# Attention keys in two 128-partition tiles of two heads each, read 64 partitions at a time, in place of four zero-padded tiles

## The diff under test

The keys of two heads now share one 128-partition tile: head 2p on partitions 0 to 63, head 2p+1 on 64 to 127. The tile is half as large, needs no zeros, and VectorE writes a pair of heads in one instruction of 128 partitions. The clearing of the keys by GpSimd and the waits on it are gone. A score matmul takes 64 partitions of the key tile as weights and the same 64 partitions of `qT` as moving data. The bias matmul, the value matmuls and the scores against the sample's cached keys (`kcz`, still zero-padded) stay at 128 partitions.

```diff
-    khal = sb("khal", [128, 4, 128], BF16)
+    khal = sb("khal", [128, 2, 128], BF16)
...
-    kz = carve(18432, [4, TMAX], BF16)
+    kT = carve(18432, [2, TMAX], BF16)
...
     def kv_of(st, t, g):
         if t < 0:
-            return khal[:, g, :], vhal[:, g, :]
-        return kz[:, g, t * 128:(t + 1) * 128], va[:, t, g, :]
+            lo = 64 * (g % 2)
+            return khal[lo:lo + 64, g // 2, :], vhal[:, g, :]
+        lo = 64 * (g % 2)
+        return kT[lo:lo + 64, g // 2, t * 128:(t + 1) * 128], va[:, t, g, :]
...
                 if first(("kv", st)):
-                    pe.wait_ge(kvi, 2 + 3 * st)
+                    pe.wait_ge(kvi, 1 + 2 * st)
...
-                        ins = pe.matmul(out[:, o:o + 128], kv_of(st, t - 1 + kt, g)[0], qT[:, c, t * 128:(t + 1) * 128], start=False, stop=(hl == 1 and kt == 1))
+                        ins = pe.matmul(out[:, o:o + 128], kv_of(st, t - 1 + kt, g)[0], qT[64 * (g % 2):64 * (g % 2) + 64, c, t * 128:(t + 1) * 128], start=False, stop=(hl == 1 and kt == 1))
...
-                    ins = pe.matmul(out[:].rearrange("p (h q) -> p h q", h=4), kz[:, g, t * 128:(t + 1) * 128], qT[:, c0:c0 + 4, t * 128:(t + 1) * 128], start=False, stop=True)
+                    ins = pe.matmul(out[:].rearrange("p (h q) -> p h q", h=4), kv_of(st, t, g)[0], qT[64 * (g % 2):64 * (g % 2) + 64, c0:c0 + 4, t * 128:(t + 1) * 128], start=False, stop=True)
...
-                if kind == "kp" and p0 == 0 and gi == 0:
-                    dve.wait_ge(kvi, 2 + 3 * sj)
                 dve.wait_ge(rhs_, RH[s])
...
-                    for half in range(2):
-                        lo, hi = 64 * half, 64 * half + 64
-                        g = 2 * p + half
-                        o = khal[lo:hi, g, :] if gi == "h" else kz[lo:hi, g, t0:t0 + n]
-                        ins = dve.scalar_tensor_tensor(o, x[lo:hi, :], cnt[lo:hi, CN_QK + 1:CN_QK + 2], ri[lo:hi, :], ALU.mult, ALU.mult)
+                    o = khal[:, p, :] if gi == "h" else kT[:, p, t0:t0 + n]
+                    ins = dve.scalar_tensor_tensor(o, x, cnt[:, CN_QK + 1:CN_QK + 2], ri, ALU.mult, ALU.mult)
...
-                dve.tensor_copy(khal[:], kz[:, :, TP - 128:TP]).then_inc(halos, 1)
+                dve.tensor_copy(khal[:], kT[:, :, TP - 128:TP]).then_inc(halos, 1)
...
-                pool.memset(kz, 0.0).then_inc(kvi, 1)
                 pool.memset(va[:, :, :, 64:65], 1.0).then_inc(kvi, 1)
```

More of the change, by code:

```diff
@@ L1411, in load_block @@
                     pool.dma_start(out=kcz, in_=ckz.rearrange("p b g k -> p b (g k)")).then_inc(kcl, 16)
-                    pool.wait_ge(kvi, 5)
+                    pool.wait_ge(kvi, 3)
                     for b4 in range(4):
```

## The program it belongs to

```python
q = qkv[..., :N_HEADS * HEAD_DIM].reshape(B, T, N_KV_HEADS, GQA_GROUP, HEAD_DIM)    # 4 x 4 heads of 64
k = qkv[..., N_HEADS * HEAD_DIM:(N_HEADS + N_KV_HEADS) * HEAD_DIM].reshape(B, T, N_KV_HEADS, HEAD_DIM)
q = rms_norm(q, q_g)
k = rms_norm(k, k_g)
...
s = jnp.einsum('bnqkgd,bnskd->bnkgqs', q, k, preferred_element_type=jnp.float32)   # contraction over 64
s = s * (HEAD_DIM ** -0.5)
s = s - alibi_slopes()[:, :, None, None] * dist[None, None]
...
return jnp.einsum('bnkgqs,bnskd->bnqkgd', probs.astype(v.dtype), v)
```

## Baseline

| | before |
|---|---|
| time, median of 3 runs | 2101.57 us (2100.06 to 2104.17) |
| profiled execution: time, span of the slowest core | 2100.02 us, 2099.0 us |
| spans of the 8 cores | 2084.0 to 2099.0 us |
| TensorE busy (matmul) | 1973.2 us, 94% |
| TensorE weight loads busy | 1010.2 us, 48% |
| VectorE busy | 859.1 us, 41% |
| ScalarE busy | 750.0 us, 36% |
| GpSimd busy | 258.5 us, 12% |
| chain that ended last | TensorE 82%, VectorE 5%, ScalarE 4%, DMA 4%, issue 4%, GpSimd 1% |

### One profiled run, no edit

One profiled execution on the slowest core, in us unless ns is written; L12 is line 12 of the kernel. 1 busy time (PEld: TensorE's weight loads), 2 busy tenths in 40 slices (PEclk: granted clock), 3 DMA queues, 4 the chain that ended last, 5 costly groups with the idle time before them and its releaser, 6 DMA issues.

```text
span 2099.0 us, 34464 instructions; the slowest of 8 cores (2084.0 to 2099.0 us)
## 1 busy us (share of the span) xinstructions
PE 1973.2 (94%) x11764; PEld 1010.2 (48%) x11764; DVE 859.1 (41%) x1744; ACT 750.0 (36%) x1505; POOL 258.5 (12%) x329
## 2 busy tenths in 40 slices
PE   6799999989999999998688999998899999999998
PEld 2454444436554444443255555554565555555554
DVE  3344432364563143226344343226646641343136
ACT  5475320253332333014466533115534322432014
POOL 2112002100001200122201200120000002100110
PEclk9899999999999999999799999999899999999999
DMA  8623443334343644348503334231544325433312
GB/s 178 125 42 61 81 80 60 57 55 82 70 74 68 100 74 73 66 69 201 118 4 69 61 61 79 53 56 31 100 79 91 61 47 95 76 67 61 66 26 91
DMA packets 39233, 157.86 MB, mean 75 GB/s; under 512 B 6280, under 2 KB 10888, under 8 KB 28552
## 3 DMA queue, kind: packets, MB, share of 16 engines
q0 software_dynamic: 22784, 129.05, 35.4%
q1 hardware_dynamic: 16280, 26.60, 4.3%
HBM read 273.66 MB, written 11.80 MB: 136 GB/s over the span
## 4 chain that ended last, share of the span: by engine, by line
PE 82%; DVE 5%; DMA 4%; issue 4%; ACT 4%; POOL 1%; SPq 0%; DVEq 0%; ACTq 0%; POOLq 0%
PE pb L994 22%; PE pb L1004 22%; PE pb L1058 9%; PE pb L1028 8%; PE pb L1036 8%; PE pb L878 3%; DMA yT<-hT 3%; PE pb L1020 2%; PE pb L984 2%; DVE nT L1246 2%; PE pb L906 1%; PE pb L1047 1%; PE pb L914 1%; DMA hT<-xT 1%; PE pb L893 1%
## 5 line engine op out<-in xcount | busy, mean ns | idle before, releaser
L994 PE MATMUL pb<-nT,wr 128*128 128x512 bf16 (+1 forms) x2560 | 472.1, 347 | 0.0
L1004 PE MATMUL pb<-arena,wr 128*128 128x512 bf16 (+1 forms) x2560 | 471.9, 347 | 0.0
L1004 PEld LDWEIGHTS pb<-arena,wr 128*128 128x128 bf16 x2560 | 229.1, 98 | 241.6
L994 PEld LDWEIGHTS pb<-nT,wr 128*128 128x128 bf16 x2560 | 229.1, 98 | 241.3
L1317 DVE TENSOR_TENSOR arena<-ad 128x512 bf16<-128x512 f32 x320 | 191.8, 616 | 283.6 <-ACT ad L1190 283.5
L1190 ACT ACTIVATE ad<-pb 128x512 f32<-128x512 f32 x320 | 163.8, 532 | 299.3 <-PE pb L994 297.7
L1074 ACT ACTIVATE sq<-hT 128x512 bf16<-128x512 f32 (+1 forms) x188 | 105.5, 561 | 372.1 <-DVE hT L1328 349.8
L1036 PE MATMUL pb<-nT,wr 128*128 128x512 bf16 (+1 forms) x960 | 194.8, 350 | 6.2 <-ACT arena L1218 6.2
L1028 PE MATMUL pb<-wr,nT 128*128 128x384 bf16 x1088 | 183.6, 331 | 4.9 <-DVE nT L1246 4.8
L1326 DVE TENSOR_TENSOR tp<-pb,rstd 128x512 f32<-128x512 f32 (+1 forms) x80 | 48.9, 611 | 340.1 <-PE pb L1004 339.9
L1058 PE MATMUL pb<-arena,wr 128*128 128x512 bf16 (+1 forms) x960 | 180.3, 351 | 2.1 <-DVE tp L1374 2.1
(11 more groups left out here) (128 smaller groups left out, 1760.8 us busy)
## 6 DMA issues: line engine op xcount, KB each, us to landing
wr<-w POOLq DMA_DIRECT2D x64, 1024.0 KB, 8.8
wr<-w_v POOLq DMA_DIRECT2D x16, 768.0 KB, 7.1
wr<-w_u POOLq DMA_DIRECT2D x16, 768.0 KB, 6.8
wr<-w_x POOLq DMA_DIRECT2D x16, 768.0 KB, 7.0
hT<-xT SPq DMA_DIRECT2D x32, 256.0 KB, 6.9
wr<-w_g POOLq DMA_DIRECT2D x8, 1024.0 KB, 8.8
yT<-hT SPq DMA_DIRECT2D x32, 256.0 KB, 3.2
wr<-w_q POOLq DMA_DIRECT2D x4, 1024.0 KB, 14.5
```

What stands on the lines that cost most here:

```text
L994: ins = pe.matmul(out[:, 0:n], w[:, kc, f % 4 * 128:(f % 4 + 1) * 128], nT[:, kc, t0:t0 + n], start=(kc == 0), stop=(kc == 7))
L1004: ins = pe.matmul(out[:, 0:n], w[:, f, :], hid[:, f, t0:t0 + n], start=(f == 0), stop=(f == 31))
```

## Timing with the edit

The kernel now needs 0.8% more time.

| | before | after |
|---|---|---|
| time, median | 2101.57 us | 2118.34 us |
| ratio after / before, 95% interval | | 1.008 (1.0066 to 1.0094) |
| spans of the 8 cores | 2084.0 to 2099.0 us | 2106.4 to 2117.3 us |
| TensorE busy (matmul), slowest core | 1973.2 us | 2009.7 us |
| VectorE busy | 859.1 us | 850.6 us |

The change made the kernel 16.8 us slower. VectorE and GpSimd have less to do, ScalarE about the same (750.0 us busy before, 753.9 after); TensorE has the same 11764 matmuls. Some executions of every kernel are slow, with the cores of one die at a lower clock: the times in this document are medians of all executions unless single ones are given, the ratios are of the undisturbed ones alone, and the medians of those give the same differences within 0.5 us.

What follows compares the result with a forecast made beforehand. The prediction took TensorE to bound the kernel, busy 60.8 of 72 us in attention merged with projections. It summed 2101.6 + 24 (row changes) - 4 (shorter eviction waits) = 2122 us, range 2095 to 2148.

Steps and rivals of the forecast that it cites:

- The cause it named: In attention's 128 score steps, rows in use change 128 to 64 behind the bias matmul and back behind four scores, costing TensorE time.
- The size of that term, 24 us: Loss at the row changes of the 128 score steps: somewhat over half of a 41 us bound, taken as 24 us.
- the 0.16 us by which neighbours overlap: Overlap at both borders of a score step; if the array must empty, up to 0.32 us a step is lost, 41 us.
- The gain from the evictions: Twelve of 24 key evictions go, about 7 us of VectorE; worth time only where TensorE waits, about 4 us.
- some six waits of TensorE: Waits for key evictions in both stages, each to gain 0.7 to 1.4 us, about 4 us in all.
- GpSimd's clearing: GpSimd's clearing of the keys was said to lie off the path; no time was given for it.
- The strongest way to the other side: Rows change for free, overlap stays, only shorter evictions count: 2097 us; no chance of its own, any faster result 0.21.

## Afterwards

### Why the prediction was right

The direction and the range held (2118.3 us in 2095 to 2148), and the forecast of 20 us more was near the 16.8 measured. That the sum came so close is partly luck: both of its terms were too small, and the errors have opposite signs. The matmul part cost 28 us where 24 were forecast, the packing gave back 7.5 where 4 were. Its terms, one by one:

1. **The cause it named is the main cause.** The prediction said that TensorE loses time wherever the rows in use change from 128 to 64, behind the bias matmul of each of the 128 score steps, and back, behind its four scores. With nothing but the score matmuls cut to 64 partitions, zeros and evictions left as they were, the kernel took 2127.1 us against 2098.9, 28 us more. In the traces the first score starts 312 ns behind the bias matmul instead of 216, and the matmul behind the last score 148 ns instead of 56; with 10 ns between the first two scores that is 198 ns a step, 25.3 us for 128 steps. The other neighbours inside a group of 64-row scores keep their 56 ns. With two steps issued as one, so two bias matmuls and then eight scores, there are half as many changes of rows and the same matmuls, and the change cost 4.4 us instead of 16.8.

2. **The size of that term, 24 us, was near, by a guess.** The prediction took the 0.16 us by which neighbours overlap as lost at both borders, 41 us in all, if the array has to empty first, and then "somewhat over half" of it; no row stood behind that share. What is lost at 2.4 GHz is 96 and 92 ns; at 1.2 GHz it is about 137 ns. That the array has to empty is not shown. The score starts 0.31 us behind a bias matmul that is drawn with 0.38 us, so no wait for its full drawn end shows; but drawn ends of matmuls are modelled. The first weight load of the scores used to start with the bias matmul, and starts 308 ns behind it now, 4 ns ahead of its own matmul. A weight load is about as long as the loss (94 to 98 ns), but the loss lies ahead of the load and not in it, so the equal size explains nothing. Whether the load is held until the array is partly empty, or for another reason, stays open. The Trainium skill, page "TensorEngine Tiling (Array Packing)", section "Key Properties", says that changing the tiling mode drains TensorE. The trace agrees that a change costs, 92 to 96 ns; it doesn't show what the engine does in that time.

3. **The gain from the evictions was set too low.** The prediction gave it 4 us, for 0.7 to 1.4 us in each of some six waits of TensorE; its own figures allow 4.2 to 8.4. With packed keys and one eviction for two heads, but matmuls still on 128 partitions, the kernel took 2091.5 us against 2098.9: 7.5 us less. One 128-partition eviction of 512 columns lasts 0.75 us like one of 64 partitions, so each pair is ready 0.75 us earlier. There were ten such waits and not six, 19.2 us in both stages (mean of eight cores); they fell to 13.2 us with the packing alone and to 12.0 in the changed kernel. Beside them the time at 1.2 GHz in attention fell, from 58.4 to 46.5 us with the packing alone.

4. **A term was missing: the clock.** In attention the cores spent 80.2 us at 1.2 GHz instead of 58.4 (mean of eight). It rose with the borders: by 39 us with the 64-row matmuls alone, by 21.8 with the whole change, by 11.5 where the borders were halved. The distance between the same two matmuls is up to twice as long at that level (427 for 216 ns, 107 for 56), so 21.8 us more of it cost at most 10.9 us, an estimate. What it did cost wasn't separated: the borders at 2.4 GHz, 25.3 us, less the 7.3 us of shorter waits for the key evictions are 18.0 us, and attention grew by 18.8. So all that the clock cost beyond some 1 us must have been taken up by other waits of TensorE that became shorter.

5. **GpSimd's clearing was off the path,** as said: no engine waited for it, its busy time fell by 7.9 us, and the part of the kernel outside attention takes 1743.1 us before and 1743.2 after.

The strongest way to the other side, rows changing for free and only the evictions counting (2097 us), is what the run with the packing alone shows: 2091.5 us, 7.5 under its base. It failed as a forecast because the change of rows isn't free.

### What to carry to other kernels

Where TensorE sets the time and its matmuls are short, zero-padding a contraction of 64 to 128 partitions can be the faster form: it costs no matmul time (56 ns from start to start either way), and it keeps the neighbours' row count, while each change between 128 and 64 rows cost 92 to 96 ns here. Count the changes in the issue order, and group the 64-row matmuls; in a group, let both halves of the array have work if the kernel allows it (tried here with four matmuls of each half and a PSUM bank for each half, in a kernel that leaves out the second four scores of its own key head). Judge a packed layout apart from the matmul that reads it: here the layout alone gained 7.5 us, in a kernel that leaves out the separation of the heads, and the matmul lost 28.

### What the hardware showed unexpectedly

- Matmuls on partitions 0 to 63 and 64 to 127 ran side by side without being asked to: issued as four of one half and then four of the other, eight scores started 13 ns apart in pairs, one of either half, and took 0.41 us instead of 0.62. So they did not start in the order of issue. The Trainium skill, page "TensorE: Matmul & The Clock Gate", section "Part 3: Packing small matmuls — row/col tiling", says that matmuls in different row groups run concurrently and start about 4 ns apart; the trace agrees on the concurrency and has 13 ns for two groups of 64 rows.
- The price of a border hardly depends on the matmul ahead of it. From 128 to 64 rows it was 96 ns behind a matmul of 512 columns; from 64 to 128 rows 92 ns behind one of 128 columns, and 102 ns behind one of 512 columns (the sample tokens' scores, 216 to 318 ns).
- Some 25 us of borders went with 39 us more at 1.2 GHz where nothing else was changed, and with 22 us more in the whole change. The granted clock was 0.91 and 0.95 in the two stretches of attention on core 2 before, and 0.85 and 0.86 with the 64-row matmuls alone, where TensorE's weight-load queue stood idle ahead of each of the 128 score steps, 49.0 us in all. In the changed kernel with half the borders and the same 64-row matmuls it was 11.5 us more, so part of it at least goes with the borders; how the rest comes about was not separated.
